# Gate and up projections of a SwiGLU encoder layer by one level of Strassen's method

### Which function is being tuned?

```python
D_MODEL = 1024
D_FF = 2816
...
def _layer(x, ..., norm2_g, w_gate, w_up, w_down):
    ...
    x = x + mix @ w_out
    h = _rmsnorm(x, norm2_g)
    x = x + (jax.nn.silu(h @ w_gate) * (h @ w_up)) @ w_down
    return x
```

### What does the change do?

One cycle takes two tiles of hidden columns (256) and 512 tokens; there are three passes over the tokens with 11 cycles each, so the weights are read three times instead of once. Per cycle, gate (and then up) is a 2 x 2 by 2 x 2 block product: 256 hidden columns in two halves, the inner dimension of 1024 in two halves, 512 tokens in two halves of 256. Seven products of quarters, each of 4 x 3 matmuls of 256 columns, replace eight. VectorE forms four sums of the weights' quarters for every gate and every up, and four sums of the tokens' quarters per pass. The standing sides of the seven products (sth, stl) are split by ScalarE and GpSimd as seven pieces of 128 x 512 in place of one of 128 x 1024 per tile. Three PSUM banks X, Y, Z take the products in the order X, Y, Z, X, Y, Z, Y; later ones are added onto what is in the bank, and ScalarE (e1, e5) and VectorE (u2, u3 and the last sums) combine the pieces between them. The down product, its split and its additions to y keep their form, with four token tiles per pass. y holds one pass in SBUF for the FFN; the rest is stored to a scratch tensor in HBM at the end of the output projection and loaded at the turn of the pass, and each pass stores its result.

```diff
--- before.py
+++ after.py
...
-        UP_BANKS = [bank[5], bank[3], bank[4]]
+        PASS = NF // 2
+        LAST = NSEG * PASS
...
+        X, Y, Z = (bank[i][:, 0:2 * P] for i in range(3))
+        SLOT_BANK = (X, Y, Z, X, Y, Z, Y)
+
+
+        S_NEEDED = {1: 2, 2: 2, 4: 3, 5: 4}
+        T_NEEDED = {1: 2, 2: 2, 4: 3, 6: 4}
+        MV_POOL = (4, 6)
+
+        def quarters(raw):
+
+            return {(i, j): raw[:, 4 * j:4 * j + 4, P * i:P * i + P] for i in range(2) for j in range(2)}
+
+        def standing(raw, i):
+
+            a = quarters(raw)
+            return (a[0, 0], sum2[:, :, :], sum1[:, :, :], a[0, 1], a[1, 0], sum4[:, :, :], a[1, 1])[i]
...
+        def moving(g, i):
+            t1, t2, t3, t4 = (t[:, :, :] for t in tsum[g])
+            return (quarter(g, 0, 0), t2, t1, quarter(g, 1, 0), t3, quarter(g, 1, 1), t4)[i]
...
+            def ffn_cycle(c, g, q):
+                last = q == PASS - 1 and g == NSEG - 1
+                column = 0 if q == PASS - 1 else c - PASS * g + 1
+                if not last:
+                    sp.wait_ge(st_lo, c * 14 + 7)
+                    ffn_load(graw, gate_cols, gate_in, column)
+                if q == 1 and g:
+                    store_y(g - 1)
+                    load_y(g)
+                if q != 0 or g:
+                    sp.wait_ge(down_lo, c * 2 - 1)
+                    ffn_down(2 * PASS - 1 if q == 0 else c * 2 - (2 * PASS * g + 1))
+                if not last:
+                    sp.wait_ge(st_lo, c * 14 + 14)
+                    ffn_load(uraw, up_cols, up_in, column)
...
-            def ffn(f, first):
-                for rw, hi, lo, s_hi, s_lo in ((graw, gh, gl, gate_hi, gate_lo), (uraw, uh, ul, up_hi, up_lo),
-                                               (draw, dh, dl, down_hi, down_lo)):
-                    pool.wait_ge(s_hi, f + 1)
-                    pool.tensor_tensor(lo[:, :, :], rw[:, :, :], f32(hi[:, :, :]), ALU.subtract).then_inc(s_lo, 1)
-
-            with pool.Fori(0, NF) as f:
-                ffn(f, False)
+            def standing_low(n, raw, i):
+                pool.wait_ge(st_hi, n * 7 + i + 1)
+                pool.tensor_tensor(stl[:, i, :, :], standing(raw, i), f32(sth[:, i, :, :]), ALU.subtract
+                                   ).then_inc(st_lo, 1)
+
...
+            def gate_low(c, g):
+
+                for i in range(7):
+                    standing_low(c * 2, graw, i)
+                    if g is not None and i in MV_POOL:
+                        moving_low(g, i)
+
+            def ffn_cycle(c, g, q):
+                if q != 0 or g:
+                    down_low(c * 2 - 2)
+                for i in range(7):
+                    standing_low(c * 2 + 1, uraw, i)
+                if q != 0 or g:
+                    down_low(c * 2 - 1)
+                if q != PASS - 1:
+                    gate_low(c + 1, None)
+                elif g != NSEG - 1:
+                    gate_low(c + 1, g + 1)
...
+            def standing_high(n, raw, s_in, c, i):
+                if i == 0:
+                    act.wait_ge(s_in, (c + 1) * 16)
+                if i in S_NEEDED:
+                    act.wait_ge(s_done, n * 4 + S_NEEDED[i])
+                wait(act, prod, n * 7 + i - 6)
+                act.activation(sth[:, i, :, :], standing(raw, i), ACT.Copy).then_inc(st_hi, 1)
...
+            def first_product(n):
+
+                act.wait_ge(prod, n * 7 + 1)
+                wait(act, comb, n * 5)
+                act.activation(e1[:, :], X, ACT.Copy).then_inc(e_done, 1)
+
...
+            def weight_sums(n, raw, s_in, c, part_):
+
+                a = quarters(raw)
+                if part_ == 0:
+                    dve.wait_ge(s_in, (c + 1) * 16)
+                    wait(dve, st_lo, n * 7)
+                    dve.tensor_tensor(sum1[:, :, :], a[1, 0], a[1, 1], ALU.add).then_inc(s_done, 1)
+                    dve.wait_ge(s_done, n * 4 + 1)
+                    dve.tensor_tensor(sum2[:, :, :], sum1[:, :, :], a[0, 0], ALU.subtract).then_inc(s_done, 1)
+                else:
+                    dve.tensor_tensor(a[1, 0], a[0, 0], a[1, 0], ALU.subtract).then_inc(s_done, 1)
+                    dve.wait_ge(s_done, n * 4 + 2)
+                    dve.tensor_tensor(sum4[:, :, :], a[0, 1], sum2[:, :, :], ALU.subtract).then_inc(s_done, 1)
+
...
+            def sum_u2(n):
+                dve.wait_ge(prod, n * 7 + 2)
+                dve.wait_ge(e_done, n * 2 + 1)
+                dve.tensor_tensor(u2[:, :], Y, e1[:, :], ALU.add).then_inc(comb, 1)
+
+            def sum_u3(n):
+                dve.wait_ge(prod, n * 7 + 5)
+                dve.tensor_tensor(u3[:, :], Y, e1[:, :], ALU.add).then_inc(comb, 1)
+
+            def last_sums(n, i, dst):
+
+                if i == 0:
+                    dve.wait_ge(prod, n * 7 + 6)
+                    dve.wait_ge(comb, n * 5 + 1)
+                    op = dve.tensor_tensor(dst, Z, u2[:, :], ALU.add)
+                elif i == 1:
+                    dve.wait_ge(e_done, n * 2 + 2)
+                    dve.wait_ge(comb, n * 5 + 2)
+                    op = dve.tensor_tensor(dst, u3[:, :], e5[:, :], ALU.add)
+                else:
+                    dve.wait_ge(prod, n * 7 + 7)
+                    op = dve.tensor_tensor(dst, Y, e1[:, :], ALU.add)
+                op.then_inc(comb, 1)
...
+            def act_low(c, j):
+                dve.wait_ge(act_hi, c * 2 + j + 1)
+                dve.tensor_tensor(actl[:, j, :], act_f[:, j, :], f32(acth[:, j, :]), ALU.subtract).then_inc(act_lo, 1)
+
+            def add_down(f, g, q, tiles=(0, 1, 2, 3)):
+                for t in tiles:
                     for half in range(2):
-                        dve.wait_ge(down_mm, f * 24 + 2 * t + half + 1)
+                        if g and q == 1 and half == 0:
+                            dve.wait_ge(y_again[t], 16 * g)
+                        dve.wait_ge(down_mm, f * 8 + 2 * t + half + 1)
                         yt = y[:, t, half * 512:half * 512 + 512]
                         dve.tensor_tensor(yt, down_bank(t, half)[:, :], yt, ALU.add).then_inc(y_add, 1)
...
+                for part_ in range(2):
+                    weight_sums(up_n, uraw, up_in, c, part_)
                 if not first:
-                    add_down(f - 1)
-                for u in range(3):
-                    dve.wait_ge(up_mm, f * 3 + u + 1)
-                    dve.wait_ge(silu_done, f * 3 + u + 1)
-                    a_ = act_f[:, u * SEG:(u + 1) * SEG]
-                    dve.tensor_tensor(a_, UP_BANKS[u][:, :], a_, ALU.mult).then_inc(act_done, 1)
-                for u in range(3):
-                    dve.wait_ge(act_hi, f * 3 + u + 1)
-                    c = slice(u * SEG, (u + 1) * SEG)
-                    dve.tensor_tensor(actl[:, c], act_f[:, c], f32(acth[:, c]), ALU.subtract).then_inc(act_lo, 1)
-
-            ffn(0, True)
-            with dve.Fori(1, NF) as f:
-                ffn(f, False)
-            add_down(NF - 1)
+                    sum_u2(gate_n)
+                sum_u3(gate_n)
+                gate_sums(c)
+                if not first:
+                    add_down(c * 2 - 2, g, q)
+                if not last:
+                    for part_ in range(2):
+                        weight_sums(c * 2 + 2, graw, gate_in, c + 1, part_)
+                if q in (0, 1) and g < NSEG - 1:
+                    token_sums(g + 1, q)
+                sum_u2(up_n)
+                tokens_low(0)
+                times(c, up_n, -1)
+                tokens_low(1)
+                sum_u3(up_n)
+                last_sums(up_n, 0, up_part[0][:, :])
+                times(c, up_n, 0)
+                last_sums(up_n, 1, up_part[1][:, :])
+                times(c, up_n, 1)
+                last_sums(up_n, 2, up_part[2][:, :])
+                times(c, up_n, 2)
+                tokens_low(2)
+                act_low(c, 0)
+                if not first:
+                    add_down(c * 2 - 1, g, q, (0, 1))
+                tokens_low(3)
+                if not first:
+                    add_down(c * 2 - 1, g, q, (2, 3))
+                tokens_low(5)
+                act_low(c, 1)
...
-            def gate_or_up(f, first, w, b0, s_lo, s_mm, s_read):
-                pe.wait_ge(s_lo, f + 1)
-                for u in range(3):
-                    if not first:
-                        pe.wait_ge(s_read, (f - 1) * 3 + u + 1)
-                    if s_mm is up_mm and u and not first:
-                        pe.wait_ge(y_add, f * 24 - 6 + u + 2)
-                    for k in range(KT):
-                        if first and s_mm is gate_mm:
-                            pe.wait_ge(h2_hi, u * KT + k + 1)
-                        op = product(pe, b0[u][:, :], (w[0][:, k, :], w[1][:, k, :]),
-                                     (h2h[:, u, k, :], h2l[:, u, k, :]), k == 0, k == KT - 1)
-                    op.then_inc(s_mm, 1)
-
-            def down(f, first):
+            def seven_products(n, c, g, q, gate):
```

(287 more changed lines are left out.)

69 lines of the change are left out of this document (15 added, 54 removed).

### What did one profiled run look like?

How to read it: one execution, slowest core, us unless ns; L and a number is a source line. 1 busy time by engine, 2 the same in 40 slices (tenths; PEclk the granted TensorE clock), 3 DMA queues, 4 the chain that set the end, 5 groups by cost and what they waited for, 6 DMA issues and landing times.

```text
span 2076.8 us, 27373 instructions
## 1 busy us (share of the span) xinstructions
PE 1916.8 (92%) x9671; PEld 1603.0 (77%) x9671; DVE 1047.5 (50%) x1796; ACT 693.7 (33%) x1437; POOL 504.9 (24%) x465
## 2 busy tenths in 40 slices
PE   4996996999599687998999999999999999999998
PEld 3795776998477685886688888888888888888887
DVE  3564656777364666545434444443434343333346
ACT  3454346888434676235311111111111111111110
POOL 1331324544233653111111111111111111111110
PEclk7997998999799898999999999999999999999999
DMA  3443522344222345100111101000110100100103
GB/s 99 142 140 93 142 74 74 104 114 132 82 82 83 108 145 195 30 0 20 41 31 31 30 30 30 30 30 30 40 40 30 30 30 30 40 30 30 30 10 121
DMA packets 147247, 135.35 MB, mean 65 GB/s; under 512 B 11668, under 2 KB 134020, under 8 KB 147180
## 3 DMA queue, kind: packets, MB, share of 16 engines
q1 hardware_dynamic: 147180, 134.50, 21.5%
HBM read 122.36 MB, written 20.98 MB: 69 GB/s over the span
## 4 chain that ended last, share of the span: by engine, by line
PE 74%; issue 8%; POOL 5%; DVE 5%; ACT 4%; SPq 1%; DMA 1%; POOLq 1%; DVEq 0%; ACTq 0%
PE bank L364 22%; PE bank L366 22%; PE bank L365 22%; PE bank L1680 2%; PE bank L1658 2%; POOL wl L883 1%; PE bank L1604 1%; PE bank L1651 1%; POOL msl L986 1%; DVE h2l L1519 1%; DVE y L1530 1%; PE bank L1652 1%; POOL qs_p0l L900 1%; POOL qm L939 1%; DVE wol L1463 1%
## 5 line engine op out<-in xcount | busy, mean ns | idle before, releaser
L1530 DVE TENSOR_TENSOR y<-bank,y 128x512 f32<-128x512 f32 x528 | 359.3, 691 | 305.7 <-PE bank L366 305.7
L364 PE MATMUL bank<-h2h,gh 128*128 128x512 f32 x528 | 208.3, 395 | 7.2 <-DVE h2h L1521 5.5
L364 PE MATMUL bank<-h2h,uh 128*128 128x512 f32 x528 | 206.1, 390 | 2.5 <-POOL ul L1001 2.5
L364 PE MATMUL bank<-hth,wh 128*128 128x512 f32 (+2 forms) x512 | 200.6, 392 | 8.4 <-POOLq L359 7.0
L364 PE MATMUL bank<-dh,acth 128*128 128x512 f32 x528 | 205.5, 389 | 2.6 <-issue 2.6
L1539 DVE TENSOR_TENSOR act_f<-bank,act_f 128x512 f32<-128x512 f32 x66 | 45.6, 691 | 319.4 <-PE bank L366 319.4
L365 PE MATMUL bank<-h2l,gh 128*128 128x512 f32 x528 | 206.1, 390 | 0.0
L366 PE MATMUL bank<-h2h,gl 128*128 128x512 f32 x528 | 206.0, 390 | 0.0
L365 PE MATMUL bank<-h2l,uh 128*128 128x512 f32 x528 | 205.9, 390 | 0.0
L366 PE MATMUL bank<-h2h,ul 128*128 128x512 f32 x528 | 205.9, 390 | 0.0
L366 PE MATMUL bank<-dh,actl 128*128 128x512 f32 x528 | 205.4, 389 | 0.0
(11 more groups left out here) (208 smaller groups left out, 4062.0 us busy)
## 6 DMA issues: line engine op xcount, KB each, us to landing
wraw<-in_w_in SPq DMA_DIRECT2D x54, 512.0 KB, 3.9
graw<-in_w_gate SPq DMA_DIRECT2D x22, 512.0 KB, 3.9
uraw<-in_w_up SPq DMA_DIRECT2D x22, 512.0 KB, 3.8
draw<-in_w_down SPq DMA_DIRECT2D x22, 512.0 KB, 3.2
bias_rows<-table_a SPq DMA_DIRECT2D x36, 192.0 KB, 3.3
out<-y SPq DMA_DIRECT2D x12, 512.0 KB, 2.6
bias<-table_b SPq DMA_DIRECT2D x28, 201.0 KB, 2.7
table_a<-line_a_dram SPq DMA_DIRECT2D x8, 576.0 KB
```

Of the source, the lines that this page charges most:

```text
L364: pe.matmul(out, lhs[0], rhs[0], start=start, stop=False, skip_group_check=True)
L1530: dve.tensor_tensor(yt, down_bank(t, half)[:, :], yt, ALU.add).then_inc(y_add, 1)
```

### How fast was the old version?

| what | value |
|---|---|
| time, median of 3 runs | 2079.27 us (2078.97 to 2080.46) |
| time of the profiled execution | 2078.93 us |
| its span in the profile | 2076.8 us |
| granted TensorE clock, mean | 0.961 |
| busy share: TensorE matmul / weight load | 92% / 77% |
| busy share: VectorE / ScalarE / GpSimd | 50% / 33% / 24% |
| waits chain: TensorE | 74% |

### What was predicted before the run?

The prediction took TensorE to bound the FFN, about half of the kernel. Its sum was 2079 - 66 (matmuls) + 231 (waits) + 5 (first and last cycle) = about 2250 us, range 2070 to 2350 us.

### Did it help?

Slower: a run takes 16.5% more time than it did.

The changed kernel takes 2423.53 us (2417.71 to 2425.51, four runs) against 2079.74 us: 1.165 times as long, 95% interval 1.163 to 1.167. The profiled execution took 2425.21 us, its span is 2423.4 us. The FFN, from 975 us to the end, grew from 1102 to 1449 us; what lies before it is unchanged.

What follows compares the result with a forecast made beforehand.

Steps and rivals of the forecast that it cites:

- The cause, as forecast: FFN: VectorE operations reading two SBUF tensors wait while GpSimd runs; the fifth product's combine stands behind four weight sums.
- Waits per cycle: FFN, TensorE: about 4 us in gate, 2.5 in up, 0.5 at the second down; 7 per cycle, 231 over 33.
- twelve VectorE operations per cycle that read two SBUF tensors: FFN, each cycle: twelve VectorE operations read two SBUF tensors and wait while GpSimd runs; example 2.36 us against 0.69 alone.
- the clock behind each wait: FFN matmuls after TensorE's waits: no added time; gate, up and down matmuls charged 0.118 us (256 columns) or 0.227 (512).
- Matmuls: Gate and up: 3168 of 512 columns (718 us) become 5544 of 256 (653 us), 66 us less; down products unchanged.
- First and last cycles: Ends of the FFN: the first and last cycle cost about 5 us more.
- the way to the other side: FFN: VectorE's waits mostly fall into slack, TensorE stays fed, kernel about 2030 us; chance of faster 0.17.

### Why the prediction had the direction and the mechanism right and the time too low

The prediction was 2250 us with a range up to 2350; the kernel takes 2423.53 us.

**The cause, as forecast.** The main cause of the 344 us is that VectorE's sums of weight quarters, which read two tensors from SBUF, and GpSimd's subtractions hold each other up, and that the combine which TensorE's fifth product needs stands behind four of these sums. In the changed kernel the four take 0.68, 2.78, 1.77 and 1.75 us, 7.0 in place of 2.8. With one operand of the sums in PSUM each took 0.69 us at most and the kernel 2169.73 us; with GpSimd's subtractions cut to 8 of every 128 columns, and both operands in SBUF, each typically took 0.68 to 0.75 us and the kernel 2067.87 us. With all work and all contention left, but the combine moved in front of the last two sums, it took 2231.28 us. The two runs that took the contention away, and this one, are single runs; they differ from the changed kernel by 192 us and more. The Trainium skill says the same of these engines: in "SBUF — State Buffer", section "Who interferes with whom", a VectorE instruction with two SBUF inputs contends with a GpSimd instruction that reads SBUF, and one with at most one SBUF input, outside its 2-port modes, does not. The runs agree on both halves: beside GpSimd's work a sum took 2.78 us with both operands in SBUF and 0.69 us with one in PSUM.

**Waits per cycle: right in sum.** The prediction had TensorE stand 4 us in gate, 2.5 us in up and 0.5 us at the second down, 7 us in all. Measured on average of the 24 cycles away from the ends and the turns of the passes: 3.2, 2.3 and 2.0 us, 7.5 in all; at that rate 239 us over 32 cycles, against 231 forecast. That the sum fits is in part luck, since gate was forecast 0.8 us too long and the second down 1.5 us too short. The second down was undersized because operations of 256 elements in front of its additions are stretched as well (in one cycle 1.53 and 1.34 us where 0.42 is normal). The prediction counted twelve VectorE operations per cycle that read two SBUF tensors; the kernel has fifteen: eight weight sums, two sums of u3 and e5, three products with a piece of up kept in SBUF, and two low parts.

**The step that failed: the clock behind each wait.** The sum put nothing for it: it charged every matmul at the distance of the full clock. In the changed kernel matmuls of 256 columns behind a wait run 0.213 us apart in place of 0.120, and those of 512 columns 0.43 in place of 0.233, at a granted clock of 0.50. Counted from the starts of all matmuls in the 32 cycles behind the first, this costs 45.9 us behind the wait in gate, 36.5 in up and 20.7 at the second down, 103 us together; 14 of them fall to the first matmul behind each wait, which takes about 0.1 us more at the full clock too. Even without those, this term alone is larger than the 74 us by which the time lies beyond the range. The trace of the kernel before showed it at the start of the FFN, after TensorE had stood for 5.46 us; the timeline there:

```profile
979.81 0.77 PE L364 MATMUL bank<-h2h,gh 128*128 128x512 f32 x1 [5.46 <-DVE h2h L1521]
980.37 0.63 PE L365 MATMUL bank<-h2l,gh 128*128 128x512 f32 x1
980.80 0.63 PE L366 MATMUL bank<-h2h,gl 128*128 128x512 f32 x1
...
983.54 0.40 PE L364 MATMUL bank<-h2h,gh 128*128 128x512 f32 x1
983.77 0.40 PE L365 MATMUL bank<-h2l,gh 128*128 128x512 f32 x1
```

The starts lie 0.43 us apart and later 0.23. The same trace has it again after a wait of 2.55 us, at 1007.65 us: the granted clock is 0.50 up to 1010.37. A kernel that is forecast to stand for 4 and 2.5 us in each cycle has to be charged for the start behind it. That standing is what brings the clock down was shown by filling the two waits with matmuls nobody reads: the granted clock rose from 0.91 to 0.96, the time lost to slow matmuls fell from 115 to 59 us in the whole FFN, and the kernel fell by about as much, to 2368.73 us.

**Smaller terms.** Matmuls: 66 us less were forecast. The distance at full clock came out a little longer than in the trace of before, 0.120 in place of 0.118 us at 256 columns and 0.233 in place of 0.227 at 512 (23 from 1213.08 to 1218.45), so 5544 x 0.120 + 1584 x 0.233 = 1034 us stand against 4752 x 0.2267 = 1077 us: 43 us less. The turn of the pass was not in the sum: the two cycles there take 53.1 us in place of 42.0, 22 us. First and last cycles were put at 5 us; they cost about 29 more than before's ends: the first cycle takes 54 us for 20 us of matmuls, the second is 4 us longer than the typical one, the last two downs, each behind its own split of the weights, lose 13 us, and the store takes 3; that is 54 us where before lost 1102 - 1077 = 25.

**Sum by the trace.** Counted from the starts of all matmuls of the FFN, TensorE's waits come to 289 us and the slower matmuls behind them to 115 us, the turns and the ends included; in the kernel before both together came to 16 us. So -43 + 289 + 115 - 16 = 345 us of the 347 us by which the span grew. The turns and the ends of the paragraph above are for the most part inside these two counts.

**What the way to the other side was worth.** The prediction named 2030 us for the case that VectorE's waits fall into slack. The run nearest to that, with GpSimd's work cut, took 2067.87 us: even with the contention gone, seven products in place of eight bring 7 us here, from single runs that lie 0.3% apart. Longer matmul distances take back 23 of the 66 us; pass turns and ends stay as well (39.5 us for a cycle at a turn in place of 31.5).

### What carries over to other kernels?

Before work is moved from TensorE to VectorE, list which of the new VectorE operations read two SBUF tensors and which GpSimd operations run beside them; if both are many, add their times to one sum, not two, and look at what stands behind them in VectorE's order. An operation of 0.4 us that TensorE waits for goes in front of long ones: this alone gave 192 of 344 us back here (one run). And a forecast wait of TensorE that returns in each cycle is charged with the slow matmuls behind it.

### What did the runs show of the hardware that was not expected?

- VectorE and GpSimd went turn by turn, one instruction each, when both had work of this kind queued: sums 1.75 to 1.78 us (0.69 alone), subtractions 1.70 to 1.74 us (1.27 alone).
- Waits of the same length and place were not alike. In the 24 cycles of the changed kernel away from ends and turns, 2.3 us in up were followed by matmuls at the lower clock 18 times and not 6 times, 2.0 us at the second down 9 times and not 6 times, and 1.8 us there 9 times by none. With the combine moved, 3.1 us at the second down were followed by slow matmuls in 19 of 24 cycles and in 5 not. What decides was not tried.
- At a granted clock of 1.00, a matmul of 512 columns took 0.233 us in the FFN of every changed kernel looked at and 0.227 us in that of the kernel before; why was not tried.
